# Two routing stages: the first pass's rows picked out of SBUF by TensorE, and products split around each tile's small steps

**Trace summary.** How to read it: one execution, slowest core, us unless ns; L and a number is a source line. 1 busy time by engine, 2 the same in 40 slices (tenths; PEclk the granted TensorE clock), 3 DMA queues, 4 the chain that set the end, 5 groups by cost and what they waited for, 6 DMA issues and landing times. The chain is left out here.

```text
span 1428.5 us, 19238 instructions
## 1 busy us (share of the span) xinstructions
PE 1334.8 (93%) x7784; PEld 631.0 (44%) x7784; DVE 574.8 (40%) x1230; ACT 332.3 (23%) x574; POOL 120.1 (8%) x278
## 2 busy tenths in 40 slices
PE   4999998999898996698999999999999999999997
PEld 2555546864454332233474444444444543333332
DVE  7849545545554331121758971001124532111106
ACT  5422432432111110010455641110001111110113
POOL 4100000001001110110200024000000000101000
PEclk9999999999998997899999999999999979999999
DMA  9711111074826899999741112211046368999995
GB/s 373 331 60 60 60 59 60 3 269 174 324 80 271 362 423 423 423 423 380 283 177 59 59 59 81 95 59 74 0 148 264 148 250 312 421 389 424 387 420 191
DMA packets 41226, 316.39 MB, mean 221 GB/s; under 512 B 7102, under 2 KB 7110, under 8 KB 21168
## 3 DMA queue, kind: packets, MB, share of 16 engines
q1 hardware_dynamic: 32808, 296.34, 51.9%
q0 software_dynamic: 7872, 17.73, 3.3%
q10 hardware_dynamic: 456, 1.08, 0.2%
HBM read 303.16 MB, written 22.56 MB: 228 GB/s over the span
## 5 line engine op out<-in xcount | busy, mean ns | idle before, releaser
L2770 PE MATMUL mix_ps<-y_t,store 128*128 128x512 f32 (+1 forms) x640 | 249.7, 550 | 1.4 <-ACT y_t L2851 1.4
L2770 PEld LDWEIGHTS mix_ps<-y_t,store 128*128 128x128 f32 x640 | 121.4, 190 | 127.2 <-issue 124.0
L2170 PE MATMUL m_ps<-store,par 128*32 128x512 f32 (+2 forms) x896 | 151.0, 597 | 0.0
L2170 PE MATMUL mix_ps<-store,par 128*32 128x512 f32 (+2 forms) x688 | 120.4, 618 | 27.2 <-DMA store<-in_gu 15.4
L1121 PE MATMUL mix_ps<-y_t,store 128*128 128x512 f32 x320 | 142.7, 599 | 0.0
L1121 PEld LDWEIGHTS mix_ps<-y_t,store 128*128 128x128 f32 x320 | 59.2, 190 | 71.6 <-issue 70.7
L2170 PEld LDWEIGHTS m_ps<-store,par 128*32 128x32 f32 (+2 forms) x896 | 47.0, 120 | 83.4 <-issue 83.4
L2300 DVE TENSOR_TENSOR m2r_a<-m2r_a,m_ps 128x256 f32<-128x256 f32 x22 | 9.3, 421 | 178.2 <-ACT m2r_a L2224 178.2
L3088 DVE TENSOR_TENSOR store<-store,m_ps 128x512 f32<-128x512 f32 x8 | 5.5, 687 | 183.5 <-PE m_ps L3072 183.5
L2170 PEld LDWEIGHTS mix_ps<-store,par 128*32 128x32 f32 (+2 forms) x688 | 37.0, 123 | 94.6 <-issue 94.6
L2192 PE MATMUL m_ps<-store,m2r_a 128*32 128x512 f32 (+2 forms) x448 | 76.3, 595 | 1.4 <-issue 0.9
(11 more groups left out here) (729 smaller groups left out, 1860.6 us busy)
## 6 DMA issues: line engine op xcount, KB each, us to landing
store<-in_gu SPq DMA_DIRECT2D x54, 2048.0 KB, 15.8
store<-in_dn SPq DMA_DIRECT2D x54, 1024.0 KB, 16.7
store<-in_w_in SPq DMA_DIRECT2D x14, 2048.0 KB, 11.0
store<-in_w_ada SPq DMA_DIRECT2D x12, 2048.0 KB, 9.8
mods<-in_gu SPq DMA_DIRECT2D x10, 2048.0 KB
mods<-in_dn SPq DMA_DIRECT2D x10, 1024.0 KB
store<-in_w_out SPq DMA_DIRECT2D x4, 2048.0 KB, 8.3
store<-y_rows SPq DMA_DIRECT2D x8, 1024.0 KB, 9.6
```

The source lines that it names most:

```text
L2170: last = pe.matmul(ps[who, 2 + j % 2, :], xt[:, k, who], w[:, k, :], start=(k == 0), stop=(k == KD - 1))
L2770: last = pe.matmul(pz[:, n % 4, cols], w[:, k, j * P:(j + 1) * P], m.a_t[:, k, cols], start=(k == 0), stop=(k == KD - 1))
```

**Starting point.**

| what | before |
|---|---|
| time, median of 3 runs | 1429.84 us (1424.71 to 1432.71) |
| the profiled execution: time, span | 1430.29 us, 1428.5 us |
| TensorE busy | 1334.8 us, 93% of the span |
| VectorE, ScalarE busy | 40%, 23% |
| first call, 362 to 424 us: span, TensorE busy, granted clock | 62.00, 56.96, 0.94 |
| first call, 424 to 447 us | 23.00, 19.70, 0.85 |
| second call, 1060 to 1128 us | 68.00, 65.90, 1.00 |
| second call, 1128 to 1152 us | 24.00, 21.26, 0.75 |
| second call, 1152 to 1163 us | 11.00, 10.00, 0.76 |
| DMA share, GB/s in 460 to 530, 530 to 600 and 600 to 660 us | 0.93, 381; 1.01, 424; 1.01, 423 |
| DMA share, GB/s in 1163 to 1260 and 1260 to 1391 us | 0.91, 363; 0.99, 404 |

**Computes.**

```python
x = x + mix @ w_out                       # first block: h + gt1 * (mix @ w_out)
h2 = rms_norm(x, norm2_g)                 # first block: also modulated by a scale and a shift
g_logits = h2 @ router_group; g_idx = argmax(g_logits)
sel = (h2 @ router_expert)[group g_idx]; v, e_idx = top_k(sel, 2)
w2 = softmax(v) * softmax(g_logits)[g_idx]
for e in range(N_EXP):                    # 32 experts of width 256, then 16 of width 512
    he = silu(h2 @ gate[e]) * (h2 @ up[e])
    y = y + comb[:, e:e+1] * (he @ down[e])
```

**Patch.** TensorE no longer waits for the gather of the first pass. VectorE makes for each tile a 128 x 128 matrix with a one where a token goes to a row of the first pass (`first_places`), and TensorE multiplies the normed rows, which are still in SBUF, by it (`first_rows`): the result is the transposed block of rows that the transposes gave before. The first gather, its token list, and the fillers behind the last tile's logits go. The job table's products and the token lists move behind the first `up`; the second gather follows them. With HV = 1 `down(0)` now stands ahead of the second pass's transposes. In the tiles before the last, a product of the mix is issued in three pieces around the transposes and the logits, and VectorE takes the sums of the next tile around `top_two`.

```diff
-        pool.wait_ge(first_r, 1)
+        pool.wait_ge(chosen, 1)
         for t in range(NT):
             pool.wait_ge(rows_in[t], 16)
-        gather(pool, m, c, 0)
-        pool.wait_ge(chosen, 1)
         gather(pool, m, c, 1)
...
-        def product(n):
+        def product(n, k0=0, k1=KD):
             t, q = n // 2, n % 2
-            if t == 0:
+            if t == 0 and k0 == 0:
                 m.stream.wait(pe, chunk0 + q)
-            if n >= begun + 2:
...
-            for k in range(KD):
+            for k in range(k0, k1):
...
+            if k1 < KD:
+                return
...
-        def logits(t):
-
-            s = slice(t * P, (t + 1) * P)
+        def turn_x(t):
+
             for h in range(2):
...
-            if t == NT - 1:
-                keep_clock(1, HALF)
+
+        def logits(t):
...
+
+        def turn_logits(t):
+
             pe.wait_ge(lg_out, t + 1)
             pe.transpose(ps[:, 5, t * NL:(t + 1) * NL], flat_t[:], m.ident[0:NL, 0:NL]).then_inc(logit, 1)
 
+        def logits_within(t, n):
+
+            turn_x(t)
+            product(n, 0, 2)
+            logits(t)
+            product(n, 2, 3)
+            turn_logits(t)
+            product(n, 3)
...
+        def first_rows(t, k0, k1):
+
+            pe.wait_ge(first_hot, t + 1)
+            pe.wait_ge(a_ready, 2 * t + 2)
+            for k in range(k0, k1):
+                last = pe.matmul(ps[:, k // 4, (k % 4) * P:(k % 4 + 1) * P], a[t][:, k * P:(k + 1) * P], of_first[:, t, :],
+                                 start=(t == 0 and k % 4 == 0), stop=(t == NT - 1 and k % 4 == 3))
+            return last
...
-        logits(0)
-        product(3)
+        logits_within(0, 3)
         product(4)
-        logits(1)
         counts(0)
         ranks(0)
-        product(5)
+        logits_within(1, 5)
         product(6)
-        logits(2)
         counts(1)
         ranks(1)
-        product(7)
+        logits_within(2, 7)
         counts(2)
         ranks(2)
+        turn_x(3)
+        keep_clock(1, HALF)
         logits(3)
-        keep_clock(1, HALF, HALF, HALF, HALF // 2)
+        turn_logits(3)
+        first_rows(0, 0, KD)
+        first_rows(1, 0, KD)
         counts(3)
         ranks(3)
-        keep_clock(1, HALF // 2)
-        pe.wait_ge(first_hot, 1)
-        for t in range(NT):
-            last = pe.matmul(p_first, of_first[:, t, :], only[:, t:t + 1], start=(t == 0), stop=(t == NT - 1))
-        last.then_inc(first_ps, 1)
+        first_rows(2, 0, KD)
         pe.wait_ge(ex_r, 1)
         pe.matmul(pd, m.tri[0:NE, 0:NE], EX, start=True, stop=True).then_inc(small, 1)
         pe.wait_ge(ready, 5)
         pe.matmul(po, e_col[:], pick[:, F:NE], start=True, stop=True).then_inc(order_ps, 1)
-        for n, to in enumerate((flat(base_at), far_at)):
-            pe.wait_ge(wide_r, n + 1)
-            pe.matmul(to, m.ones[0:NE, :], flat(wide[:, 2 * n:2 + n, :]), start=True, stop=True).then_inc(spread, 1)
-        keep_clock(1, HALF, HALF)
-        pe.wait_ge(c.got[0], 16)
-        for k in range(KD):
-            last = pe.transpose(ps[:, k // 4, (k % 4) * P:(k % 4 + 1) * P], xg[:, 0, k * P:(k + 1) * P], m.ident[:])
-        last.then_inc(x.tr, 1)
-        for b in range(2):
-            pe.wait_ge(hot, b + 1)
-            for i in range(NT * b, NT * b + NT):
-                last = pe.matmul(pt, roh[:, i, :], joh[:, i, :], start=(i == 0), stop=(i == 2 * NT - 1))
+        pe.wait_ge(wide_r, 1)
+        pe.wait_ge(rk_r, 1)
+        pe.matmul(flat(base_at), m.ones[0:NE, :], flat(wide[:, 0:2, :]), start=True, stop=True).then_inc(spread, 1)
+        first_rows(3, 0, 4).then_inc(half, 1)
+        pe.wait_ge(wide_r, 2)
+        pe.matmul(far_at, m.ones[0:NE, :], wide[:, 2, :], start=True, stop=True).then_inc(spread, 1)
+        first_rows(3, 4, KD).then_inc(x.tr, 1)
+
+    def table_products(pe):
+
+        pe.wait_ge(wide_r, 3)
+        pe.matmul(flat(ends_at), m.ones[0:NE, :], flat(wide[:, 3:5, :]), start=True, stop=True)
+        pe.wait_ge(hot, 2)
+        for i in range(2 * NT):
+            last = pe.matmul(pt, roh[:, i, :], joh[:, i, :], start=(i == 0), stop=(i == 2 * NT - 1))
         last.then_inc(table, 1)
...
-        act.wait_ge(first_hot, 1)
+        act.wait_ge(first_hot, NT)
         act.activation(rk[:], pr, ACT.Copy).then_inc(rk_r, 1)
-        act.wait_ge(x.tr, 1)
+        act.wait_ge(rows_in[2], 16)
         for h in range(2):
+            act.wait_ge((half, x.tr)[h], 1)
             act.activation(x.xt[:, 4 * h:4 * h + 4, :], ps[:, h, :].rearrange("p (k n) -> p k n", k=4), ACT.Copy)\
...
+        def first_places(t0, t1):
+
+            dve.wait_ge(rank, t1)
+            st.link(dve.tensor_copy(nth[:, t0:t1], pr[:, t0:t1, e0]))
+            for t in range(t0, t1):
+                ts(of_first[:, t, :], c.row_of[:], nth[:, t:t + 1], both[:, t, e0:e0 + 1], ALU.is_equal, ALU.mult).then_inc(first_hot, 1)
...
+        add_product(0)
+        add_product(1)
         for t in range(NT):
-            add_product(2 * t)
-            add_product(2 * t + 1)
             if t == NT - 1:
+                first_places(0, NT - 1)
                 turned(t)
             normed(t)
...
                 turned(t)
+                add_product(2 * t + 2)
             top_two(t)
+            if t < NT - 1:
+                add_product(2 * t + 3)
...
-        dve.wait_ge(rows_in[1], 16)
-        tt(only[:], ids[:, :, 0], both[:, :, e0], ALU.mult)
-        dve.wait_ge(rank, NT)
-        tt(of_first, rows_of(c.row_of[:], NT), over(pr[:, :, e0], P), ALU.is_equal).then_inc(first_hot, 1)
+        first_places(NT - 1, NT)
...
+        dve.wait_ge(order_ps, 1)
+        dve.tensor_copy(c.order[:], po).then_inc(x.order_r, 1)
...
+        dve.wait_ge(x.tr, 1)
...
-        dve.wait_ge(order_ps, 1)
-        dve.tensor_copy(c.order[:], po).then_inc(x.order_r, 1)
-
+
+    def token_lists(dve):
+        st = Steps(dve, own_t)
+        ts, stt = dve.tensor_scalar, dve.scalar_tensor_tensor
         dve.wait_ge(table, 1)
         st.link(ts(dest[:, 0, :], pt, T - 0.5 - 8192.0, -float(T), ALU.is_gt, ALU.mult))
         stt(c.token[:, 1:], pt[:, 1:], 8192.0, dest[:, 0, 1:], ALU.add, ALU.add).then_inc(chosen, 1)
...
-        sp.wait_ge(c.got[0], 16)
+        sp.wait_ge(x.tr, 1)
...
-            pe.wait_ge(c.got[i % 2], 16 * (i // 2 + 1))
-            if i:
-                pe.wait_ge(xa, i)
-                pe.wait_ge(xd, i)
+            pe.wait_ge(c.got[i % 2], 16 * ((i + 1) // 2))
+            pe.wait_ge(xa, i)
+            pe.wait_ge(xd, i)
...
-            pe.wait_ge(xa, i + 1)
-            pe.wait_ge(xd, i + 1)
             for k in range(KD):
+                if k % 4 == 0:
+                    pe.wait_ge((xa, xd)[k // 4], i + 1)
...
         for j in range(NJ):
             up(j)
+            if j == 0:
+                x.table_products(pe)
+                turn_h(0)
+                if HV == 1:
+                    down(0)
+                    turn(1)
+                continue
             if j % HV == HV - 1 and j + 1 < NJ:
                 turn(j // HV + 1)
-            if j:
+            if j > 1 or HV > 1:
...
+            if j == 0:
+                x.token_lists(dve)
```

More of the change, by code:

```diff
@@ L1653, in mix_and_route @@
         (sem(n) for n in ("ready", "both", "cnt", "small", "spread", "rank", "hot", "tab", "own", "ex", "wide", "ord"))
-    first_hot, first_ps, first_r = (sem(n) for n in ("fhot", "fps", "fr"))
-    a_done, chosen = x.exps, x.chosen
+    first_hot, half = sem("fhot"), sem("half")
+    a_done, chosen, own_t = x.exps, x.chosen, sem("ownt")
     shift_ps, shift_r, shift_rows, w_r = (sem(n) for n in ("shps", "shr", "shrow", "wr"))
@@ L1681, in mix_and_route @@
     dest = sb("dest", [P, 1, NS])
-    xg = m.y_t[:].rearrange("p k n -> p (k n)").rearrange("p (b n) -> p b n", b=4)
     e0 = c.units[0][0]
     assert c.base[e0] == 0 and c.cap[e0] == P
-    only, of_first = sb("only", [P, NT]), a[1][:, 256:768].rearrange("p (t n) -> p t n", t=NT)
+    nth, of_first = sb("nth", [P, NT]), m.t_row[:].rearrange("p (t n) -> p t n", t=NT)
     x.hs, x.h, x.ht = a[1][:, 256:512], a[1][:, 512:768], a[1][:, 768:1024].rearrange("p (k n) -> p k n", k=2)
@@ L1697, in mix_and_route @@
     eye = m.ident[0:NE, 0:NE]
-    pc, pd, po, p_first = ps[0:NE, 6, 0:NE], ps[0:NE, 6, 32:33], ps[0:1, 4, 448:448 + NR], ps[:, 6, 500:501]
-    ends_at = ps[:, 6, 128:128 + 2 * NE].rearrange("p (a b) -> p a b", a=2)
-    base_at, far_at = ps[:, 2, 0:2 * NE].rearrange("p (a b) -> p a b", a=2), ps[:, 3, 0:NE]
+    pc, pd, po = ps[0:NE, 6, 0:NE], ps[0:NE, 6, 32:33], ps[0:1, 4, 448:448 + NR]
+    ends_at = ps[:, 5, 320:320 + 2 * NE].rearrange("p (a b) -> p a b", a=2)
+    base_at, far_at = ps[:, 7, 256:256 + 2 * NE].rearrange("p (a b) -> p a b", a=2), ps[:, 5, 416:416 + NE]
     pr = ps[:, 7, 0:NT * NE].rearrange("p (t e) -> p t e", t=NT)
@@ L1740, in gpsimd @@
             pool.memset(where[:, 1, e:e + 1], float(c.cap[e])).then_inc(ready, 1)
-        pool.wait_ge(first_r, 1)
```

(42 more changed lines are left out.)

**Forecast.** Both expert stages start late, behind the store, gather and job-table products. Second call about 11 us less, 10 kept; first call 6 + 3, counted as 5; 1430 - 15 = 1415 us, range 1406 to 1425.

**Effect.** Change in run time: -1.1%.

The changed kernel takes 1412.82 us (median of 4 runs, 1411.20 to 1415.81) against 1429.26 us (4 runs, 1424.71 to 1432.71): ratio 0.9891, 95% interval 0.9871 to 0.9911, 16.4 us less. The profiled execution took 1413.25 us with a span of 1411.5 us, 17.0 less than before.

The account below looks back on a forecast made before the run.

Parts of the forecast that it names:

- Second call, head start of 8.7 us: Second call, last logits to first expert product: store and gather leave the path, so that product starts 8.7 us sooner.
- The table products back behind that product, 2.7 us: Second call, behind first expert product: table products cost 3.24 and some 0.5 us, less about 1 us TensorE waited anyway.
- Half of the clock's 2.6 us back: Second call's first expert product: 9.69 us against 7.13 in the first call, a low clock's 2.6 us; half returns.
- The split hides 1 us on each of three tiles, 3 us in each call: Tiles' mix products: splitting around small steps hides a 0.61 us copy and its neighbour, about 1 us on three tiles.
- A second gather issued late: First call: second gather issued some 9 us behind the first expert product's start; its 3.18 us wait grows to perhaps 7.
- First call, 9 us of head start: First call: start 6 us earlier, 3 us from tiles; late gather and later weights limiting the stage leave 5 us.
- The strongest way to a slower kernel: Both expert stages: late gathers and bunched weight loads outwait the head start, clock low; about 1438 us; slower 0.06.

Follow-up runs that it names:

- table amid: Changed kernel with the table products issued after the fifth of eight chunks of the first expert product, token lists ahead of VectorE's share: 1414.13 us.

**Why the prediction was right in sum, and where its terms were not.**

The forecast was 1415 us (1406 to 1425), 10 us from the second call and 5 from the first; measured are 1412.8 us against 1429.3, with 10.9 and 6.5 us. The forecast's terms for the second call (8.7 + 3 - 2.7 + 1.3) add up to 10.3, not to the "about 11" that it writes; that changes nothing in its sum, which keeps 10. That the total came so near is in part luck: the clock's and the first call's tiles' terms were too small, the second call's tiles' and the table's too large, and a wait was left out. The main cause of the gain is twofold: in the second call the first expert product starts 10.6 us behind the last logits instead of 19.7, since TensorE no longer waits for the first pass's stored and gathered rows nor for VectorE's table before its first expert product, and keeps its clock meanwhile; in the first call the split products let the stage's tiles through 5.9 us sooner. With the split alone the kernel took 1420.5 us; with the picks and the moved table but whole products, 1419.2.

- *Second call, head start of 8.7 us: right.* From the last logits to the first expert product 19.74 us became 10.63, 9.1 less. But the forecast told it as the store and gather taken off the path, and booked the table's move only as a cost. With the rows picked by TensorE and the table left in front, that distance was still 18.36 us and the whole kernel 1427.2 us: VectorE's table was the next wait, 3.59 us long. With the split alone, rows still gathered, it was 17.81 us and 1420.5 us. So the picks bring nothing without the table's move; the table's move without the picks was not run, and by an estimate from that trace it would leave some 15.0 us.
- *The table products back behind that product, 2.7 us: too dear.* Start to start, first to second expert product, the stretch went from 11.02 to 9.35 us. The expert product itself got 2.8 us faster (9.69 to 6.87), so the table cost some 1.1: at full clock it takes 1.97 us, not 3.45, and it covers the 1.0 us for which TensorE waited for h.
- *Half of the clock's 2.6 us back: all of it came.* The granted clock was 0.73 from the last logits to the first expert product and 0.76 beyond it, and is 1.00 in both stretches now. Two things do that. The early picks, 24 products of the first three tiles, keep the clock up to the expert product: without them, and with waits of 3.77 and 2.14 us in their place, the granted clock was 0.62 there, the last picks took 2.08 us for 1.16 and the kernel 1421.2 us (in its profiled execution 5.0 us of the loss lie in the two stages). But the expert product itself took 7.03 us without them too, and 9.70 with them and the table in front: what gave its clock back, the 2.6 us that the forecast meant, is the table's move. The Trainium skill, page "TensorE: Matmul & The Clock Gate", section "What's actually happening", says that the throttled state is the default and activity releases it; the kernel without the early picks agrees, with TensorE busy for 7.17 of 13.4 us at a granted 0.62. The fillers of the kernel before (products whose results nobody reads) did not hold it, although the records show TensorE busy for 18.96 of 21.70 us there at a granted 0.73; why not, no run here tells.
- *The split hides 1 us on each of three tiles, 3 us in each call: mis-sized both ways.* In the second call the tiles gave 1.56 us. The forecast took the eviction's 0.61 us as idle time, but the second half of the transposes ran beside it; the waits on TensorE were 0.34 and 0.36 us a tile, and by what is left of the sum a product in three pieces costs 0.2 us. In the first call they gave 5.94: the first tile there had a wait of 1.72 us for VectorE, and then records at half speed (granted clock 0.83 over 371 to 378 us and 0.63 over 378 to 384; 1.00 over the whole stretch in the changed kernel). With the split put back to whole products and all else changed, the first call took 4.6 us longer and the second 1.25.
- *A second gather issued late: the wait in the second call was left out.* The forecast saw it in the first call alone. In the second TensorE now waits 1.42 us for it behind the second expert product. In the first the forecast had a wait of 7 us; it was 1.90. The gather was issued 10.6 us behind the first expert product's start, near the forecast's 9, but took 6.65 us from its issue and not 9.36 as before, and the down product in front of the wait took 5.27 us, 1.6 of them owed to a low clock that hid as much of the wait.
- *First call, 9 us of head start (6 from the start, 3 from the tiles) of which 5 stay, for the late gather and since later weights limit the stage: right size, the second reason wrong.* The first expert product starts 12.2 us earlier, counted from the stage's first product (5.9 from the tiles, 6.3 behind them), and 6.5 stay. The other 5.7 are not lost at the long wait for weights: in eight kernels that wait ended 80.6 to 81.2 us after the second pass's expert product, wherever that lay, so the stage moves with that product's end, and the loss lies before it, at the second pass's rows. With the split alone that end came at the same point, 97.30 us, though the first expert product started 5.8 us later: in the first call the picks and the moved table added nothing to the split (with whole products they gave 1.9 us). The gather of those rows runs beside weight loads. Issued 2.6 us earlier it landed no earlier (88.88 us after the stage's first product, 88.42 in the changed kernel); with the one 2 MB load that the first expert product's end frees held back until the rows had landed, they came in 3.2 us at most instead of 6.65, the second pass's expert product ended 3.5 us earlier (1.9 from the wait, 1.6 from a down product at full clock), and the kernel took 1410.4 us. So part of the head start was spent on freeing a weight slot early, whose load then held up the rows that the next pass needed. The Trainium skill, page "DMA: Bandwidth & Descriptors", section "Issuing engines are not separate DMA queues", says that transfers started by different engines run on the same DMA engines and interleave; the 3.2 us at most against 6.65 agree with it, though the share each gets is not seen in the trace.

The strongest way to a slower kernel, waits in both expert stages longer than the head start with a low clock, did not come: the new waits are 1.90 and 1.42 us.

**What to carry to other kernels.**

When a wait on a store and a gather is to be taken away, look first for what is ready second: here VectorE's table was ready within 0.1 us of the gathered rows (1146.37 and 1146.29 us), and the new route of the rows gained nothing until the table's consumers were moved too. In this kernel real work of TensorE's in the waits of the last tile kept its clock at no cost in time, and taking it out made the kernel slower; the fillers of the kernel before, in the same place, did not. In a stage that streams weights, look for the event to which the end of the wait for weights keeps its distance (here 80.6 to 81.2 us in eight kernels), and gain time ahead of it. Try holding loads for later passes back until the small gather for the next one has landed; here that brought its rows at least 3.5 us sooner.

**What was not expected of the hardware.**

- Less work took longer: without 24 picks (5.9 us of records in the second call: 3.84 and 2.03) the kernel was 8.3 us slower; in its profiled execution, 7.3 us longer, 5.0 lie in the two stages that lost them and 2.3 ahead of both.
- Behind one wait of 3.59 us the next 34 records took half as long again: 0.63, 3.61 and 9.70 us against 0.40, 1.97 and 7.03.
- A gather of 128 rows took 3.2 us at most, 6.65, 9.36 (before) and 9.68 (table amid) from issue to use, with different weight loads beside it; only the first two were measured with nothing changed but one load.
